# Decoder layer on eight cores: the first two key strips multiplied together, tile by tile of x

## The diff under test

For strips 0 and 1 the order of the loads, of the roundings on ACT and of the subtractions on DVE is changed, in the same way on all three. Before it is: first half of strip 0, x0, second half of strip 0, x1 to x7, first half and second half of strip 1. After it is: first half of strip 0, x0, x1, first half of strip 1, x2, x3, second halves of strips 0 and 1, x4 to x7.

TensorE does strips 0 and 1 in a new function `first_keys(n, k)`, three matmuls for one tile k of one strip: (0,0), then `warm_up(8)`, then (0,1), (1,0), (1,1), and from k = 2 on both strips in turn. The low part of strip 2 is made by VectorE, right behind `gate_w`, and no longer by GpSimd; GpSimd starts with strip 3, and its bias tables 0 and 1 follow strips 3 and 4.

```diff
-WARM_START, WARM_NORMS = 9, (17, 12)
+WARM_START, WARM_GAP, WARM_NORMS = 9, 8, (17, 12)
...
-        return n < 2 or UNITS[SPLIT_UNITS[n]][0] == "q" or n >= GROUP_B + PARTS - 1
+        return n < 3 or UNITS[SPLIT_UNITS[n]][0] == "q" or n >= GROUP_B + PARTS - 1
...
             load_first_half(0)
-            load_tokens(0)
-            load_second_half(0)
-            for k in range(1, KT):
+            for k in range(2):
                 load_tokens(k)
             load_first_half(1)
+            for k in range(2, KT // 2):
+                load_tokens(k)
+            load_second_half(0)
             load_second_half(1)
+            for k in range(KT // 2, KT):
+                load_tokens(k)
...
-            for n in range(2, VALUES_END[0]):
+            for n in range(3, VALUES_END[0]):
                 split_low(n)
-                if n < 4:
-                    make_bias(n - 2)
+                if n < 5:
+                    make_bias(n - 3)
...
+            def first_keys(n, k):
+
+                if k == 0:
+                    pe.wait_ge(first_half_lo[n], 1)
+                elif k == KT // 2:
+                    parts_wait(pe, n)
+                pe.wait_ge(x_lo_done, k + 1)
+                hi, lo = part(True, n), part(False, n)
+                rows = slice(k * P, (k + 1) * P)
+                for t, (w, x) in enumerate([(hi, x_hi), (hi, x_lo), (lo, x_hi)]):
+                    mm = pe.matmul(ps[:, n, :], w[:, rows], x[:, k, :], start=(k == 0 and t == 0),
+                                   stop=(k == KT - 1 and t == 2))
+                if k == KT - 1:
+                    mm.then_inc(split_used, 1)
+
             pe.wait_ge(ident_made, 1)
             warm_up(WARM_START)
-
-
-            for n in range(4):
+            first_keys(0, 0)
+            warm_up(WARM_GAP)
+            first_keys(0, 1)
+            first_keys(1, 0)
+            first_keys(1, 1)
+            for k in range(2, KT):
+                first_keys(0, k)
+                first_keys(1, k)
+
+
+            for n in (2, 3):
                 whole_unit(n)
...
                .then_inc(gate_w_split, 1)
+            split_low(2)
             w = HD // 2
```

More of the change, by code:

```diff
@@ L646, in key_value_unit @@
                     for k in range(4 * half, 4 * half + 4):
[L647 to L652, removed]
                         rows = slice(k * P, (k + 1) * P)
@@ L1122, in _ @@
             round_first_half(0)
-            round_tokens(0)
-            round_second_half(0)
-            for k in range(1, KT):
+            for k in range(2):
                 round_tokens(k)
             round_first_half(1)
+            for k in range(2, KT // 2):
+                round_tokens(k)
+            round_second_half(0)
             round_second_half(1)
+            for k in range(KT // 2, KT):
+                round_tokens(k)
             for n in range(2, PARTS):
@@ L1438, in _ @@
             low_first_half(0)
-            low_tokens(0)
-            low_second_half(0)
-            for k in range(1, KT):
+            for k in range(2):
                 low_tokens(k)
             low_first_half(1)
+            for k in range(2, KT // 2):
+                low_tokens(k)
+            low_second_half(0)
             low_second_half(1)
+            for k in range(KT // 2, KT):
+                low_tokens(k)
             vec.wait_ge(cols_loaded, 16)
```

## The computation

```python
h = x @ w_in[l]                                   # x: 512 x 1024
fq, fk, fv, ff, dq, dk, dv, cq, ck, cv = jnp.split(h, split_points, axis=-1)
```

## Where the time went without the edit

| | |
|---|---|
| median of 3 runs | 351.11 us (350.68 to 352.05) |
| the profiled execution's own time | 349.54 us |
| span of its slowest core (core 5) | 347.5 us, all cores 345.6 to 347.5 us |
| PE busy | 329.3 us (95%) |
| DVE, ACT, POOL busy | 220.5, 186.2, 30.0 us |
| chain that ended last | PE 81%, DVE 8%, ACT 4%, issue 3%, DMA 2% |
| DMA | 74.87 MB, 215 GB/s over the span |

### Profiler output for the unedited kernel

The page is one execution under the profiler, slowest core; times in us unless marked ns, Lnnn a source line. Parts: engine busy times, 40 slices in busy tenths (PEclk is TensorE's granted clock), DMA queues, the critical chain, the costliest instruction groups (busy, mean ns, idle before and its releaser), DMA issues.

```text
span 347.5 us, 4845 instructions; the slowest of 8 cores (345.6 to 347.5 us)
## 1 busy us (share of the span) xinstructions
PE 329.3 (95%) x1725; PEld 228.6 (66%) x1725; DVE 220.5 (63%) x442; ACT 186.2 (54%) x339; POOL 30.0 (9%) x23
## 2 busy tenths in 40 slices
PE   6899999999999999997999997999989999999991
PEld 5677877666777676556679997967434555555550
DVE  2741442667686376688714448646977777788876
ACT  3733413854444443757125556542886777777770
POOL 0049604250000000000000000000000000000000
PEclk9899999999999999999899999899999999999998
DMA  6999957693000323479996953999799999998001
GB/s 177 313 276 352 335 171 235 205 272 131 0 0 2 119 64 92 153 263 290 330 323 185 307 179 126 299 301 304 201 313 323 337 344 346 305 311 303 0 0 31
DMA packets 21094, 74.87 MB, mean 215 GB/s; under 512 B 2373, under 2 KB 2501, under 8 KB 20685
## 3 DMA queue, kind: packets, MB, share of 16 engines
q1 hardware_dynamic: 20618, 71.40, 63.9%
q10 hardware_dynamic: 453, 3.17, 3.3%
HBM read 74.29 MB, written 0.27 MB: 215 GB/s over the span
## 4 chain that ended last, share of the span: by engine, by line
PE 81%; DVE 8%; ACT 4%; issue 3%; DMA 2%; SPq 0%; DVEq 0%; ACTq 0%
PE ps L655 13%; PE ps L716 12%; PE ps L673 12%; PE ps L999 9%; PE ps L1015 8%; PE ps L883 4%; PE ps L748 4%; PE ps L782 3%; PE ps L943 2%; PE ps L927 2%; PE ps L894 2%; PE ps L1047 2%; PE ps L1041 2%; DMA x_raw<-x_window 2%; PE ps L763 2%
## 5 line engine op out<-in xcount | busy, mean ns | idle before, releaser
L1092 ACT ACTIVATE w_hi<-ring 128x1024 fp32r<-128x1024 f32 x49 | 50.8, 1053 | 34.0 <-PE ps L655 13.4
L1417 DVE TENSOR_TENSOR w_lo<-ring,w_hi 128x1024 fp32r<-128x1024 f32 x40 | 49.1, 1249 | 8.8 <-ACT w_hi L1092 8.8
L655 PE MATMUL ps<-x_hi,w_hi 128*128 128x512 f32 x64 | 27.1, 423 | 3.0 <-DVE x_lo L1435 2.9
L1169 ACT ACTIVATE prob_rows<-prob_rows,neg_max 66x512 f32<-66x512 f32 x20 | 14.4, 722 | 23.1 <-DVE neg_max L1539 23.1
L999 PE MATMUL ps<-ring,tab_rows 128*66 128x512 f32 x56 | 26.4, 593 | 0.0
L1417 DVE TENSOR_TENSOR w_lo_more<-ring,w_hi_more 128x1024 fp32r<-128x1024 f32 x16 | 19.4, 1223 | 10.4 <-ACT w_hi_more L1092 10.4
L673 PE MATMUL ps<-w_hi,x_hi 128*128 128x512 f32 x64 | 25.9, 405 | 0.0
L655 PE MATMUL ps<-x_lo,w_hi 128*128 128x512 f32 x64 | 25.6, 401 | 0.0
L655 PE MATMUL ps<-x_hi,w_lo 128*128 128x512 f32 x64 | 25.5, 398 | 0.0
L673 PE MATMUL ps<-w_lo,x_hi 128*128 128x512 f32 x64 | 25.0, 390 | 0.0
L673 PE MATMUL ps<-w_hi,x_lo 128*128 128x512 f32 x64 | 24.9, 390 | 0.0
(11 more groups left out here) (246 smaller groups left out, 742.1 us busy)
## 6 DMA issues: line engine op xcount, KB each, us to landing
ring<-stream SPq DMA_DIRECT2D x97, 512.0 KB, 11.0
extra<-stream SPq DMA_DIRECT2D x18, 512.0 KB, 10.7
forget_rows<-stream SPq DMA_DIRECT2D x7, 512.0 KB, 11.8
prob_rows<-stream SPq DMA_DIRECT2D x6, 512.0 KB, 11.0
x_raw<-x_window SPq DMA_DIRECT2D x8, 256.0 KB, 7.4
ring<-stream SPq DMA_DIRECT2D x4, 256.0 KB, 7.2
mem_t<-mem_cols ACTq DMA_DIRECT2D x1, 1024.0 KB, 11.9
mem_tok<-mem_rows ACTq DMA_DIRECT2D x1, 1024.0 KB, 15.2
```

Source lines behind the costliest of these rows:

```text
L655: mm = pe.matmul(ps[:, bank, :], w[:, rows], x[:, k, :], start=(k == 0 and t == 0), stop=(k == KT - 1 and t == 2))
L1092: act.activation(part(True, n), slot(u), ACT.Copy).then_inc(part_hi, 1)
L1169: act.activation(row, row, ACT.Exp, bias=neg_max[:, m:m + 1], scale=-1.0, accum_out=den[:, m:m + 1]).then_inc(exp_done, 1)
L1417: vec.tensor_tensor(part(False, n), slot(u), part(True, n).bitcast(F32), ALU.subtract)\
```

## Timing with the edit

The kernel now needs 0.7% less time.

The changed kernel took 349.05 us, the median of 5 runs (348.31 to 349.32), beside 351.11 us (350.41 to 352.36) for the kernel before on the same chip: a ratio of 0.993, 95% interval 0.9901 to 0.9958. The forecast was 348.9 us, 2.2 us less than before. The time, the range and the sign came out.

A forecast was written before the change was run, and what follows sets the result against it. TensorE's matmul chain loses time at the head to a late x1 and a slow clock. 0.93 + 1.56 - 0.19 - 0.17 = 2.13, 2.2 another way; 351.11 - 2.2 = 348.9 us, range 348.3 to 349.6.

The forecast's parts named there:

- x1's landing: Start of (0,1): x1, now third in the load queue, lets it start at 9.10 instead of 10.03, 0.93 us saved.
- The warm-up in the gap: Between (0,0) and (0,1): 16 instructions take 1.9 us, from 7.0 to 8.9, hidden beside the wait for x1.
- rival (A): Gap before (0,1): the warm-up runs at half clock, 350.1 us, or the clock falls anyway, 350.5 us; chance 0.10.
- The clock: Seven slow matmuls from 10.03 us: with the gap filled they run at full clock, 1.56 us saved.
- The wait for x4: At (0,4): both second halves and x4, ninth in the queue, make it start at 14.24, 0.17 us lost.
- rival (D): Loads at the front: landings go by piece, not place; x1 lands near 8.6 as before, 349.8 us; chance 0.07.
- Strip 2 on VectorE: Before strip 2: `gate_w` takes 0.19, the low part is ready at 19.66, costing 0 to 0.1; GpSimd would cost 0.7 us.
- Rival (C): At strip 2: VectorE loses the race to GpSimd, strip 2 starts 2.2 us later than before, 353.3 us; chance 0.05.
- The rest of the kernel passes it on: From strip 2 to the end: the 2.2 us gained in front reaches the end unchanged.
- (B): At the query strips: GpSimd's late bias overlaps VectorE's low parts, giving back 1.1 us, 350.0 us; chance 0.12.

The follow-up runs named there:

- e2: The changed kernel without the warm-up in the gap (0 instead of 8): median 349.93 us, ratio 0.9984 to the kernel before.
- e7: The changed kernel with no warm-up in the gap and strip 2's low part back on GpSimd: median 349.63 us, ratio 0.9982 to the kernel before.
- e12: The changed kernel with 12 warm-up multiplications at the start instead of 9 and none in the gap: median 349.49 us, ratio 0.9985 to the kernel before.
- e5: The changed kernel measured again, unchanged, in 12 runs: median 349.55 us, ratio 0.9975 to the kernel before.
- e3: The kernel before with eight warm-up matmuls behind (0,0) and nothing else: median 349.33 us, ratio 0.9979 to the kernel before.
- e6: The changed kernel with four warm-up multiplications in the gap instead of eight: median 349.38 us, ratio 0.9985 to the kernel before.
- e4: The changed kernel with strip 2's low part back on GpSimd: median 349.86 us, ratio 0.9987 to the kernel before.
- e10: The changed kernel with 14 warm-up multiplications at the start instead of 9 and 4 in the gap instead of 8: median 348.42 us, ratio 0.9959.

## Afterwards

### Why the prediction came out, and where it did not

The time and the sign were right; the size of the gain, 2.2 us, was not: 1.34 us in the mean core and 1.0 us in the time. The forecast was built on core 5 of one execution and hit the median of five runs with luck, as the five runs of before were high by 1.0 us. Point by point, on the 16 core profiles of the changed kernel (two executions) against the forecast:

| | before, mean of 16 | forecast | after, core 5 | after, mean of 16 |
|---|---|---|---|---|
| (0,0) starts | 6.60 | 5.85 | 6.10 | 6.80 |
| (0,1) starts | 9.49 | 9.10 | 9.04 | 10.20 |
| (0,4) starts | | 14.24 | 14.93 | 15.78 |
| strip 2 starts | 22.11 | 19.71 | 20.50 | 21.39 |

The last line differs by 0.72 between before and after, where the runs give 1.34; with cores that scatter by a microsecond that is what 16 of each can say. The spans of these same cores differ by 0.81 on average, so in them nearly all of the gain is made before strip 2. The last column is 1.68 us later than the forecast: 1.10 of it has arisen by (0,1), 0.44 more by (0,4), 0.14 behind it.

*x1's landing, 0.93 saved: right.* Third place in the queue had its ACT start at 6.9 to 7.3 us on average in the old order and at 6.7 to 7.8 in the new. Where nothing stands in the gap (e2, e7, e12) the 24 cores start (0,1) at 8.52 on average against 9.49 before: 0.97 us.

*The warm-up in the gap, hidden at 1.9 us: wrong, and the largest miss.* The step took (0,0) at 5.85 from core 5, the earliest of its execution. x0's rounding starts anywhere from 4.3 to 7.3 us, so the mean (0,0) is at 6.80; three matmuls and 1.95 us of filling end at 9.5, a microsecond behind x1. And on 6 of the 16 cores the 16 instructions ran at 0.19 to 0.23 us each instead of 0.117. On three of them (cores 4 and 7, e5's core 4), idle for 1.9 to 3.1 us ahead of (0,0), the granted clock fell; on the other three (core 6, e5's cores 0 and 1) the matmuls were slow from (0,0) on, so it had not come up yet, on e5's core 0 after an idle time of only 0.70 us. A late x0 is thus the main reason, but not the only one. So (0,1) starts 0.7 us later than before and not 0.9 earlier. The prediction had this as rival (A), at 10.7 for all cores or none; it happened on a part of the cores, in both executions.

*The clock, 1.56 saved: the mechanism right, the term too large.* 13 of 16 core profiles of before have a granted clock of 0.50 before 20 us, and 4 of 16 of after; one more of before and three more of after were at half speed by their matmuls, with no record of it. What the prediction read as one cause, an idle time and then a fall, is therefore two: some cores start the tiles with a clock that has not risen yet. But the clock's gain and the filling's wait are one bargain: 0.43 us together (e2 against after), 0.52 in the old order (e3). That it would be "1.00 through the first 20 us on all cores" was wrong: it fell where x0 or x4 was late.

*The wait for x4, 0.17 lost: wrong.* "I take a piece's landing by its place in the queue and not by its name" held for the third place and not for the ninth. ACT's start on the ninth piece is at 12.2 to 12.5 us on average in the old order (five kernels) and at 12.9 to 13.4 in the new (nine kernels), the eighth at 11.4 to 11.8 and 11.9 to 12.5. In the new order the eighth piece is a weight half and the ninth the first x tile behind two of them. This is rival (D), true of these two places. It made waits of up to 2.0 us at (0,4) in the changed kernel, with a second fall of the clock behind one, and of up to 2.56 in its variants (e6, core 3). By the eleventh place the two orders are level again (14.3 to 14.7 us in the old one, 14.3 to 14.9 in the new one). Why the pieces behind weight halves land later no run shows.

*Strip 2 on VectorE: right in its durations* (0.19 for `gate_w`, 1.22 for the strip, strip 3 on GpSimd behind it), though on core 5 it ran to 20.24 and not to 19.62, as `cols` came later. It was worth 0.74 ± 0.16 us in the changed kernel, where 0.7 was given; that the two agree is luck, as half of it comes from strip 3 (e4). The prediction names that row ("before it stood behind the bias that waits for the tables") and gives it no price. Rival (C) was seen on no core, but on 6 of the 56 core profiles of the new order with strip 2 on VectorE, TensorE was there first and lost 0.2 to 1.1 us; the worst is e2's core 6, where `cols` came at 19.15 and strip 2's low part stood behind it. By the Trainium skill, GPSIMD Engine Reference (Specifications), GpSimd shares its SBUF interfaces with VectorE and contends with instructions that have two SBUF inputs; the traces agree: 2.34 us for the same subtraction beside GpSimd, 0.19 without it.

*The rest of the kernel passes it on: right, but for (B).* From strip 2's start to the query strips it is 36.9 us on nearly every core (36.85 to 37.01; only e4 and e7, where GpSimd makes strip 2, have up to 38.29), and from there to the first norm 106.15; only what is given back at the query strips and the 1.5 us of the first norm's clock (74.9 or 76.5 us between the norms, and 73.4 on three cores) come on top. That luck was on 43 of the 112 core profiles of all kernels, on 1 to 5 of 8 in each; the kernel before alone has 5 in one profile and 1 in the other. (B) is real and small: cores whose strip 2 begins before 21 us lose 0.30 us on average between the query strips and the first norm (16 of 49 over 0.3 us), cores behind 21.5 us lose 0.06. In the changed kernel's first profile it was 0.05; in e10, the earliest, 0.69.

The traces also bear out (B)'s condition, that the broadcast "lands no earlier in absolute time": on those early cores, whose strip 2 begins at 20.19 on average, GpSimd's first late bias starts at 55.12, and on the late ones, with strip 2 at 22.32, at 55.43. Of 2.13 us only 0.31 are left. By the Trainium skill, DMA: Bandwidth & Descriptors (Queues, rings and completion order), a DMA engine takes turns between its queues by packet. The prediction concluded from it that (B) would cost nothing. The traces decide otherwise: from the issue of the store to the late bias it takes 12.3 us on the early cores and 10.5 on the late ones, so a store that is issued earlier gains little here; why, no run shows. What then costs time, as in e10, is the overlap of GpSimd's bias with VectorE.

*What hid the miss.* The slowest of eight cores in the profiled execution is the same 347.5 us before and after, and 2.2% of all core executions of after are over 348 us against 10.2% of before. The change makes most cores faster and leaves a few late ones, and the metric sees the late ones.

### What to carry to other kernels

A warm-up that fills a gap is free only while the work ahead of the gap is on time; size it by the latest start of that work over all cores, not by the profiled one, and put the rest in front, where nothing waits behind it. Take landings from all eight cores, and trust the place in a queue only as long as the same kinds of pieces stand around it. When one change has several parts, ask of each what bounds without the others: one part here was worth nothing alone and 0.74 us with the rest.

### What the runs showed of the hardware that was not expected

The price that VectorE pays beside GpSimd does not follow the size of its instruction. On core 5 of after a subtraction on 128x1 took 2.27 us beside GpSimd's 2.39 (up to 2.38 elsewhere), as long as the 128x32 one, and a custom reduction over 128x32 took 2.38 in e7 instead of 0.18: each waits until GpSimd's instruction is done. The other way it goes too: in e10 GpSimd's bias took 2.72 and 2.15 us beside VectorE's low parts, and 0.69 and 1.29 otherwise.

An idle time of 2.02 us on a busy core (core 0 of after) was followed by a fall of the clock, and so was one of 2.04 (e2, core 1); a wait of 0.73 us (core 5) was not. But the length alone does not decide it: of the seven waits of 2.0 us or more for x4 in the kernels of the new order five were followed by a fall, and two were not, 2.02 and 2.56 us on cores 0 and 3 of e6. What decides no run shows.
